# Encoder layer on eight cores: the order of five loads and the places of eight late modulation pieces

**Profile.** The page is one execution under the profiler, slowest core; times in us unless marked ns, Lnnn a source line. Parts: engine busy times, 40 slices in busy tenths (PEclk is TensorE's granted clock), DMA queues, the critical chain, the costliest instruction groups (busy, mean ns, idle before and its releaser), DMA issues.

```text
span 2146.7 us, 47222 instructions; the slowest of 8 cores (2113.5 to 2146.7 us)
## 1 busy us (share of the span) xinstructions
PE 1650.7 (77%) x16564; PEld 853.1 (40%) x16774; DVE 1116.8 (52%) x1994; ACT 1462.9 (68%) x1747; POOL 354.2 (17%) x307
## 2 busy tenths in 40 slices
PE   1666657588776779779889788899878998976655
PEld 1555445355444436333334343334333333433222
DVE  2667665415555320558742656662355774256763
ACT  1777765477887878676767678788868878763320
POOL 2236555016425000200000210000030000011000
PEclk9887878598888776989999989999989999998978
DMA  9943430586986205312236212114511223532336
GB/s 220 216 137 105 146 104 12 89 128 110 166 155 169 80 2 171 116 56 74 70 101 195 100 46 60 55 60 146 179 60 50 70 64 101 178 112 96 92 113 191
DMA packets 131895, 235.83 MB, mean 110 GB/s; under 512 B 18320, under 2 KB 75440, under 8 KB 130644
## 3 DMA queue, kind: packets, MB, share of 16 engines
q1 hardware_dynamic: 111364, 186.08, 28.6%
q0 software_dynamic: 20304, 46.71, 11.7%
HBM read 236.41 MB, written 34.09 MB: 126 GB/s over the span
## 4 chain that ended last, share of the span: by engine, by line
PE 48%; DVE 20%; ACT 11%; issue 10%; DMA 5%; POOL 2%; SPq 2%; DVEq 1%; POOLq 0%; ACTq 0%
PE ps L1013 12%; PE ps L1000 11%; PE ps L1267 8%; PE ps L1289 6%; ACT arena L2050 5%; DMA arena<-x_rot 3%; DVE arena L1824 2%; DVE arena L1826 2%; DVE arena L1835 2%; ACT arena L1945 2%; PE ps L1202 2%; PE ps L1065 1%; PE ps L907 1%; PE ps L892 1%; PE ps L959 1%
## 5 line engine op out<-in xcount | busy, mean ns | idle before, releaser
L2050 ACT ACTIVATE arena<-ps 128x1024 bf16<-128x1024 f32 x1024 | 1027.5, 1029 | 294.3 <-PE ps L1000 263.6
L1000 PE MATMUL ps<-arena 64*128 64x512 bf16 x2048 | 435.0, 419 | 138.2 <-ACT arena L2050 136.0
L1013 PE MATMUL ps<-arena 128*128 128x65 bf16 x8192 | 461.2, 202 | 38.7 <-DVE arena L1534 24.7
L1013 PEld LDWEIGHTS ps<-arena 128*128 128x128 bf16 x8192 | 331.6, 102 | 304.6 <-issue 304.2
L1267 PE MATMUL ps<-arena 128*128 128x512 bf16 x1308 | 360.8, 390 | 38.2 <-DVE arena L1826 27.0
L1000 PEld LDWEIGHTS ps<-arena 64*128 64x128 bf16 x2048 | 105.0, 94 | 464.6 <-issue 448.7
L1289 PE MATMUL ps<-arena 128*128 128x512 bf16 x653 | 177.6, 387 | 36.7 <-DVE arena L1835 23.4
L848 POOL DMA_DIRECT2D out<-arena x16 | 8.8, 547 | 1052.0 <-DVE arena L1879 1052.0
L1267 PEld LDWEIGHTS ps<-arena 128*128 128x128 bf16 x1408 | 113.6, 100 | 122.9 <-issue 55.0
L1826 DVE SCALAR_TENSOR_TENSOR arena<-ps,arena 128x510 f32<-128x510 f32 x176 | 131.8, 749 | 18.7 <-DVE arena L1824 0.5
L1824 DVE SCALAR_TENSOR_TENSOR arena<-ps,arena 128x511 f32<-128x511 f32 x176 | 131.9, 750 | 18.3
(11 more groups left out here) (146 smaller groups left out, 1894.2 us busy)
## 6 DMA issues: line engine op xcount, KB each, us to landing
arena<-wup_s SPq DMA_DIRECT2D x220, 256.0 KB, 2.7
arena<-wdn_s SPq DMA_DIRECT2D x176, 256.0 KB, 3.1
arena<-x_rot SPq DMA_DIRECT2D x32, 1024.0 KB, 10.7
wup_s<-w_up_p POOLq DMA_DIRECT2D x4, 2816.0 KB, 28.2
arena<-w_dn_p SPq DMA_DIRECT2D x22, 512.0 KB, 4.4
arena<-w_ada_p POOLq DMA_DIRECT2D x8, 1024.0 KB, 12.3
arena<-x_rot SPq DMA_DIRECT2D x16, 512.0 KB, 3.8
x_s<-arena POOLq DMA_DIRECT2D x16, 512.0 KB, 2.9
```

Source lines behind the costliest of these rows:

```text
L1000: mm = e.matmul(ps[:, 2 * (G % 2) + kv, :], lhsT=kT[hp, kt * 128:(kt + 1) * 128], rhs=qT[hp, qb, :], start=True, stop=True)
L1013: mm = e.matmul(ps[:, 4 + kv, j * 65:(j + 1) * 65], lhsT=P[G % NP][:, kv, j * 128:(j + 1) * 128], rhs=Vx[:, kt, kv, :], start=(kt == 0 and ...
L2050: e.activation(out=P[G % NP], in_=ps[:, 2 * (G % 2):2 * (G % 2) + 2, :], func=AF.Exp, scale=0.125).then_inc(S("exp_rdy"), 1)
```

**Starting point.**

| | before |
|---|---|
| time, median of 3 runs | 2142.93 us (2140.22 to 2145.99) |
| time of the profiled execution | 2148.28 us |
| its span, slowest core (core 0) | 2146.7 us |
| spans of the 8 cores | 2113.5 to 2146.7 us |
| mean granted TensorE clock of the cores, share of full speed | 0.875 to 0.890 |
| busy, share of the span: TensorE, ScalarE, VectorE, GpSimd | 77%, 68%, 52%, 17% |
| chain of waits, 0 to 560 us: DMA of `x_rot`, DMA of `w_ada_p` | 13.2%, 3.4% |

**Task.**

```python
c_act = jax.nn.silu(c)
mod = (c_act @ w_ada[l] + b_ada[l])[:, None, :]            # 6 parts of 1024
shift1, scale1, gate1, shift2, scale2, gate2 = jnp.split(mod, 6, axis=-1)
u = adaln_modulate(x, shift1, scale1)                       # layer norm, * (1 + scale) + shift
q, k, v, glu = jnp.split(u @ w_in[l], split_cols, axis=-1)
attn = rms_norm(gqa_attention(rope(rms_norm(q)), rope(rms_norm(k)), v))
h = a * jax.nn.sigmoid(g)                                   # a, g: the halves of glu
h = rms_norm(jax.nn.silu(layer_norm(depthwise_conv(h))) @ w_conv_pw2[l])
x = layer_norm(ALPHA * x + gate1 * (jnp.concatenate([attn, h], -1) @ w_o[l]))
u = adaln_modulate(x, shift2, scale2)
val, gt = jnp.split(depthwise_conv(u @ w_up[l]), 2, axis=-1)
x = layer_norm(ALPHA * x + gate2 * ((gelu(gt) * val) @ w_down[l]))
```

**Patch.** The rows of the second position are now loaded only when the first part of `w_ada` has landed (semaphore `wa_in0`), behind the rotary table of the first position. `badag` (1 MB, the offsets that are added to the gates) leaves the start of SyncE's queue for the end of its list of projection loads, with a semaphore of its own, for which the first "Mx" now waits. The eight "M" pieces stand behind items 27, 34, 41, 48, 55, 62, 69 and 76, instead of 18, 25, 35, 41, 47, 53, 59 and 65.

```diff
@@ first_quarter
-    for h, s in enumerate((18, 25, 35, 41, 47, 53, 59, 65)):
+    for h, s in enumerate(range(27, 83, 7)):
         put(s, "M", h)
         put(s + 1, "Mx", h)
@@ prog_sp
             load_x(0)
-            for (dst, src) in ((gkq, gkq_d), (gbc, badag_d), (rke[0:32], ropee_d)):
+            for (dst, src) in ((gkq, gkq_d), (rke[0:32], ropee_d)):
                 e.dma_start(out=dst, in_=src).then_inc(S("const_in"), 16)
+            load_rope(0)
+
+            e.wait_ge(S("wa_in0"), 16)
             load_x(1)
-            load_rope(0)
             for p in range(NPOS):
                 if p + 2 < NPOS:
                     load_x(p + 2)
                 if p + 1 < NPOS and p + 1 != HALO:
                     load_rope(p + 1)
+            e.dma_start(out=gbc, in_=badag_d).then_inc(S("badag_in"), 16)
@@ rope views, rope_kg
-                    ... ("const_in", 16 * 3)
+                    ... ("const_in", 16 * 2)
@@ mod_late (VectorE)
                 if h < 4:
                     k, hs = h // 2, slice(hf * 512, (hf + 1) * 512)
+                    if h == 0:
+                        e.wait_ge(S("badag_in"), 16)
                     e.tensor_tensor(out=gbc[:, k, hs], in0=ps[:, bank(u), :], in1=gbc[:, k, hs], op=ALU.add).then_inc(S(bank_sem(u)), 1)
```

More of the change, by code:

```diff
@@ L724, in views @@
                 if p == HALO:
-                    return n, rke[:n, 1, :], 8, 64, ("const_in", 16 * 3)
+                    return n, rke[:n, 1, :], 8, 64, ("const_in", 16 * 2)
                 return n, rkq[:, 1, t * 64:(t + 1) * 64], 8, 64, ("rkq_in", 16 * (OWNPOS.index(p) + 1))
@@ L1379, in rope_kg @@
                 if r == 0:
-                    e.wait_ge(S("const_in"), 16 * 3)
+                    e.wait_ge(S("const_in"), 16 * 2)
                 if r >= 2:
```

**After the run.** New time over old: 0.9960, so close to no change.

The changed kernel took 2135.97 us (median of 21 runs, 2125.68 to 2171.43) against 2143.13 us (median of 21, 2135.03 to 2235.19): ratio 0.9960 with a 95% interval of 0.9944 to 0.9976, that is 0.4% or about 8.6 us faster (5.1 to 12 us). Medians and extremes here are over all runs, while ratios, intervals and mean spans leave out the slow executions, in which one die ran at a lower clock and its cores took longer.

What follows compares the result with a forecast made beforehand. A load, not an engine, was taken to end the wait at the start and at attention's beginning. 2 + 11.3 - 1 = 12.3 us off 2142.9 us gave 2130.6 us; predicted 2131 us, between 2122 and 2140 us.

Steps and rivals of the forecast that it cites:

- The wait for the late weights: Beginning of attention: TensorE's 15.46 us stand at the first late piece shrinks by 11.3 us; about 4 us stay.
- The nine items are truly won: Beginning of attention: nine more items ahead of the first late piece fill 11.3 us of wait; weights' landing does not move.
- 1 us for shared PSUM bank and VectorE: First window: last late pieces share a PSUM bank and VectorE with the first convolution normalisation, a loss of 1 us.
- The start, predicted 2 us earlier: Start: the second position's last rows land 2 us earlier, about 46.5 us, and so the whole projection stage.
- The 3 us set down for the offsets' transfer: Start: without `badag`, about 3 us of transfer leave the path to the first modulation.
- The folding of the gates 5 us later, off the path: Last late piece goes from item 65 to 76; folding begins some 5 us later, needed only in the second window.
- 2 + 11.3 - 1 = 12.3 us: Slowest core's span: 2 us at the start plus 11.3 us at attention's beginning, less 1 us for shared bank and VectorE.

**Why the prediction was right in its sign and its range, and too large in size.**

**The main cause.** The change made the kernel 0.4% faster (2143.13 to 2135.97 us; ratio 0.9960, interval 0.9944 to 0.9976), for two reasons. The main one is the place of the late modulation pieces, the first above all: TensorE no longer stands before weights that have not landed (11.9 us in the mean of the eight cores before, 1.5 us after). With the pieces moved alone the mean of the eight cores' spans, averaged over executions, fell by 4.9 us (standard error 1.1). With the first piece put back to item 18, and all the rest of the change kept, the wait was 11.3 us and the time that of the kernel before (ratio 0.9996, 0.9972 to 1.0020); the mean span was 2124.6 us, against 2117.9 us for the changed kernel and 2128.6 us before. The other reason is a side effect: the wait for the gate offsets adds one instruction to VectorE's program, and items 447 to 1023 (the last nine of the sixteen query blocks) take 830.4 instead of 833.9 us (means of eight cores). That instruction added alone to the kernel before gave 2.2 us (0.8) of the mean span. How the win divides is not settled: with the instruction taken out of the changed kernel only 2.6 us (1.0) of its 10.7 us were left, less than the pieces give alone.

**The wait for the late weights, predicted at 15.46 us less 11.3 us, about 4 us left.** The mechanism was right. The wait fell by 10.3 us in the mean of the cores; nine more items stand ahead of the piece, at the 1.25 us an item that was assumed (on one core two exps follow each other at 416.60 and 417.85 us).

**"The nine items are truly won, if nothing later in the first window is tied to a fixed time", with 1 us for shared PSUM bank and VectorE.** This is the step that failed. Something was tied to a fixed time, and it came at once, not with the last pieces: the first piece's result must be taken out of its bank by VectorE, and VectorE was building the convolution's diagonal weights until 430.2 us on the slowest core, 19.56 us from the landing of their load (`ws`) on. Behind the next item TensorE needs that bank. In the old places, ten items and the second late piece lay between the first piece and that product; now there is one item. TensorE waits 4.0 us there (mean of the cores; 4.7 us with the pieces moved alone), four times the 1 us set aside. So 10.3 us less of one wait and 4.0 us of a new one leave 6.3 us of the 10.3 us (11.3 less 1) that were forecast; from the start of attention to the end of block 6 the traces show 7.6 us less. The exchange of that single piece's place cost 6.7 us (1.7) of the mean span, though its one trace does not show where. Taking this second wait away was not tried.

**The start, predicted 2 us earlier.** It was 0.7 us (first modulation at 56.1 instead of 56.8 us), and at the start of attention 0.2 us (377.7 instead of 377.9 us). The two halves of `w_ada` landed 4.1 and 4.8 us earlier, but the rows that were held back still came last, 0.7 us earlier than before. It is the hold that frees `w_ada`, and not the leaving offsets (`badag`): with the offsets at the end and no hold the halves landed at 31.1 and 45.5 us, as before (31.0 and 45.0 us). The 3 us set down for the offsets' transfer stand in no row, but they came out: on one chip modulation began at 58.1 us with the old order of loads and at 54.7 us with the offsets at the end and no hold. The hold then gives 2.5 us back (57.1 to 57.3 us with it), more than the 1 us left for it between these 3 us and the 2 us forecast. While `w_ada` was in flight the rows crept: without the hold, their first half landed at 20.3 us on one core and their second at 45.3 us; the second half of `w_ada` landed 0.3 us behind them. The Trainium skill, page "DMA: Bandwidth & Descriptors", section "Queues, rings and completion order", says that each DMA engine alternates between the queues that have work, a whole packet at a time. Two queues that share the engines agree with these landings; no run here measured the packets.

**The folding of the gates 5 us later, off the path.** No new wait of TensorE for the folded weights appeared: the only ones stand in the last 50 us, 4.8 us in the mean of the cores before and 4.3 us after. That held.

**What the prediction did not have: 3.5 us at items 447 to 1023.** With one satisfied wait added to VectorE in the kernel before, this stretch fell to 831.1 us, and with the wait moved from VectorE to SyncE in the changed kernel it rose to 834.0 us. Loads and late pieces leave it as it is: it was 834.4 us with the pieces moved alone and 830.3 us with the loads alone, which carry the instruction. That the instruction does it is shown. The way it takes was read at one place on all cores of eight traces: the additional instruction shifts which operation stands at place 2107 of VectorE's instructions (its waits counted), so a gap of 0.46 us stands ahead of block 6's end or does not, TensorE's next wait is for instance 3.30 or 2.75 us, and the half clock falls on a stretch with slack or on one without. On the 27 cores with half the clock there the stretch took 833.9 to 834.6 us, on 35 of the other 37 it took 829.7 to 830.9 us. On one core of the changed kernel without the instruction the granted clock was 0.50 from 1093.4 to 1099.2 us, which is 1.2 of 2.4 GHz, behind a wait of 2.41 us. The Trainium skill, page "TensorE: Matmul & The Clock Gate", section "Part 1: The HAM clock gate", has just these two levels, granted by how busy TensorE has been; the trace agrees with both. In the eight traces all 488 gaps between two VectorE operations that are 0.34 to 0.38 us longer than usual for the pair stand 128 instructions or a multiple of it apart, within two; what happens there every 128 instructions no run here shows.

**The sum.** Predicted 2 + 11.3 - 1 = 12.3 us. Measured in pieces: 0.2 at the start of attention, 6.3 at the first late piece and 3.5 in items 447 to 1023, 10.0 us, against 11.0 us between the mean spans of the two profiled executions (2131.0 and 2120.0 us) and 8.6 us by the ratio of the times. The time is that of the slowest of eight cores, which scatter by some 30 us in each execution, so 1 or 2 us of such a sum cannot be placed. That the size came so near is partly luck: the predicted terms alone give 6.5 us here, and the kernel with the same loads and places but without the additional instruction on VectorE was 0.25% faster than the kernel before (ratio 0.9975), some 5.4 us.

**What to carry to other kernels.**

When a piece of work is moved behind a load it waited for, look at what takes its result away: a buffer or bank that is emptied by an engine in program order is tied to that engine's longest operation, and the wait moves there. Before a gain of less than half a per cent is put down to the change that was meant, add the same number of instructions to the old kernel without the meaning: here one idle wait on VectorE shortened the later stretch by 2.8 us on average, and by 4 on most cores. A load that is held back to free the way for another must still land in time: here the hold brought `w_ada` 4 to 5 us forward and cost 2.5 us of start.

**What was not expected of the hardware.**

Items 447 to 1023 have nearly the same length on most cores and in most kernels, in steps: 829.7 to 830.9 us or 833.9 to 834.6 us, whatever time they began at; which of the two goes with the granted clock of some 6 us near their beginning. A core of one kernel can show the other kernel's length (one of eight each in the kernel before, in the changed one and in the one with the wait on SyncE). Which clock a core gets there goes in most cases with a gap on VectorE, and such gaps (0.34 to 0.38 us longer than usual) stood at places 128 of its instructions, or a multiple of it, apart. The starts of attention fall into two groups as well: 372.3 to 374.3 us on three cores of the changed kernel and 378.9 to 381.4 us on five, though modulation began within 2.1 us on all eight; why was not followed.
